# Hybrid decoder layer with routed experts: the rows of the last two experts added by one-hot products instead of by scatter and load

### Which function is being tuned?

```python
def mixer_sublayer(x, ...):          # 16 heads of three kinds of attention, 512 tokens, width 1024
    ...
    return x + (y @ w_out)

def hierarchical_moe(h, w_gr, b_gr, w_er, b_er, w_gate, w_up, w_down):
    """Top-1 group (weight = group prob) then top-2 experts in that group (renormalised softmax)."""
    g_prob = jax.nn.softmax(hf @ w_gr + b_gr, axis=-1)
    g_w, g_idx = lax.top_k(g_prob, 1)
    ...
    e_val, e_idx = lax.top_k(e_logits, MOE_TOPK)
    e_w = jax.nn.softmax(e_val, axis=-1) * g_w
    ...
    for g in range(N_GROUPS):
        act = jax.nn.silu(gate) * up * combine[:, :, g, :, None]
        y = y + jnp.einsum('bsef,efd->bsd', act, w_down[g])

x = mixer_sublayer(x, ...)
x = x + hierarchical_moe(rms_norm(x, ln2_g[l]), ...)
return rms_norm(x, final_norm_g)
```

### What was edited?

- The rows of the last two experts (`FOLD = 2`) are no longer copied to `y_slot` nor scattered. ScalarE multiplies them by the weights of their slots and rounds them (`round_y`), VectorE makes the low part (`split_y`), and TensorE adds them to the tiles of tokens by products with one-hot matrices, `fold_hot`, one for each of the two experts and each tile (`fold_rows`): 32 products of 128 x 512 in all.
- `fold_hot`, the mask of the rows that are still read from `y_dram` (`kept`, which holds weight or zero) and the diagonals of tiles 2 and 3 are made by VectorE in the first turn of experts, behind its second expert (`prepare_fold`).
- The weights of all rows go to `weight_dram` and are fetched by slot with two indirect transfers, behind the first four experts.
- `y_dram` is filled with `x` ahead of the experts, as rows that were never scattered are now read (times zero).
- SyncE waits for the scatters of the last two experts of the turn before the last only, and GpSimd's loop gathers ahead of the scatter of the expert two places earlier.
- VectorE combines tiles 0 and 1 (was: tile 1), TensorE tiles 2 and 3 (was: 0, 2 and 3). The last expert's product goes to two other banks; the 4 filling products (`TAIL_SPINS`) are gone.

```diff
--- before.py
+++ after.py
@@ -49,7 +49,7 @@
 MIX_BANKS = [5 + m % 3 if m < 4 * TILES else 3 + m % 4 for m in range(6 * TILES)]
 
 K_CUT, Q_CUT = 3, 4
-SUM_TILES, TAIL_SPINS = (0, 2, 3), 4
+SUM_TILES, FOLD = (2, 3), 2
 START_SPINS, GAP_SPINS, END_SPINS = (24, 4, 8, 8), 4, 2
 FIRST_CUT = 4
 
@@ -181,6 +181,8 @@
         dve_tick, pool_tick = sb("dve_tick", [1, UNITS]), sb("pool_tick", [1, 2 * SETS])
         fullest = sb("fullest", [1, 4])
         turns_i = sb("turns_i", [1, 2], I32)
+        weight_at, slot_weight = sb("weight_at", [P, FOLD], I32), sb("slot_weight", [P, FOLD])
+        fold_token, fold_from, kept = sb("fold_token", [P, FOLD]), slot_f, token_low
 
 
 
@@ -222,7 +224,8 @@
         at[0] = 0
         x_slot3 = part(front, D)
         xT = part(front, 2 * WHOLE * P).rearrange("p (r c s) -> p r c s", r=2, c=WHOLE)
-        weight_diag = set0[:, 4 * D:4 * D + TILES * TOPK * P].rearrange("p (t k s) -> p t k s", t=TILES, k=TOPK)
+        fold_hot = sb("fold_hot", [P, FOLD, TILES, P], F32R)
+        weight_diag = [[neg_tri, neg_ones], [before, sb("last_diag", [P, P])]]
         y_slot = wide[:, :].rearrange("p (r d) -> p r d", r=SETS)
         o_flat = o_all[:, :, :].rearrange("p c t -> p (c t)")
         at[0] = 0
@@ -234,6 +237,7 @@
         first_hot = front[:, 2 * D - TILES * P:2 * D].rearrange("p (t s) -> p t s", t=TILES)
         place_hot, place_low, place_high = (part(front, TOPK * TILES * COLS // 2).bitcast(BF16)
                                             .rearrange("p (n s) -> p n s", n=TOPK * TILES) for _ in range(3))
+        y_high, y_low = (set2_low[:, i * FOLD * D:(i + 1) * FOLD * D].rearrange("p (j d) -> p j d", j=FOLD) for i in range(2))
         y_pairs = [set0[:, 0:2 * D], set0[:, 2 * D:4 * D], set1[:, 0:2 * D], set1[:, 2 * D:4 * D]]
 
         bank = [ctx.enter_context(nc.psum_tensor(f"bank{i}", [P, 512], F32)) for i in range(8)]
@@ -242,6 +246,7 @@
 
         h2_dram = nc.dram_tensor("h2_dram", [SEQ, D], F32).ap()
         y_dram = nc.dram_tensor("y_dram", [SEQ * TOPK, D], F32).ap()
+        weight_dram = nc.dram_tensor("weight_dram", [SEQ * TOPK, 1], F32).ap()
 
 
         x_in, gain_in, small_in = [sem(f"x_in{t}") for t in range(TILES)], sem("gain_in"), sem("small_in")
...
@@ -315,7 +322,11 @@
 
         def sum_bank(t, half):
 
-            return bank[{0: (0, 1), 2: (2, 3), 3: (7, 4)}[t][half]]
+            return bank[((0, 1), (3, 4), (5, 6), (7, 2))[t][half]]
+
+        def y_bank(j, half):
+
+            return sum_bank(TILES - FOLD + j, half)
 
         def xT_chunks(lo, hi):
 
@@ -368,6 +379,8 @@
                 load_w(n, 0)
                 sp.wait_ge(w_low[0], n + 1)
                 load_w(n, 2)
+            for k in range(TOPK):
+                sp.dma_start(y_dram[k * SEQ:(k + 1) * SEQ, :], x).then_inc(y_made, 16)
             sp.wait_ge(mixed, 4 * TILES)
             load_gu(0, 0)
             load_down(0, 0)
@@ -387,6 +400,10 @@
             load_down(3, 3)
             sp.wait_ge(turns_ready, 1)
             turns = sp.value_load(turns_i[0:1, 0:1], min_val=EXPERT_TURNS, max_val=EXPERT_TURNS * SLOT_TURNS)
+            last = sp.value_load(turns_i[0:1, 1:2], min_val=EXPERT_TURNS - 1, max_val=EXPERT_TURNS * SLOT_TURNS - 1)
+            sp.wait_ge(slots_ready, 1)
+            sp.dma_start(weight_dram.rearrange("(t p k) o -> p k t o", p=P, k=TOPK), weight[:, :, :].unsqueeze(3),
+                         allow_slow_non_contiguous=True).then_inc(weight_stored, 16)
             with sp.Fori(1, turns) as it:
 
                 for b in range(SETS + 1):
@@ -398,8 +415,9 @@
                         load_down((it % EXPERT_TURNS) * SETS + (b - 1), b - 1)
 
 
+            scatters = [sp.to_reg(turns * 16), sp.to_reg(last * 16)]
             for b in range(SETS):
-                sp.wait_ge(scattered[b], turns * 16)
+                sp.wait_ge(scattered[b], scatters[b >= SETS - FOLD])
             for t in range(TILES):
                 sp.dma_start(y_pairs[t], y_dram[t * P * TOPK:(t + 1) * P * TOPK, :]
                              .rearrange("(p k) d -> p (k d)", k=TOPK)).then_inc(y_in[t], 16)
@@ -463,6 +481,7 @@
             pool.wait_ge(h2_stored, 16 * TILES)
             pool.wait_ge(turns_ready, 1)
             turns = pool.value_load(turns_i[0:1, 0:1], min_val=EXPERT_TURNS, max_val=EXPERT_TURNS * SLOT_TURNS)
+            last = pool.value_load(turns_i[0:1, 1:2], min_val=EXPERT_TURNS - 1, max_val=EXPERT_TURNS * SLOT_TURNS - 1)
             last_token, last_row = pool.to_reg(SEQ - 1), pool.to_reg(SEQ * TOPK - 1)
             pool.wait_ge(slots_ready, 1)
 
@@ -491,12 +510,25 @@
 
             for b in range(1, SETS):
                 gather(0, b)
-            with pool.Fori(0, turns) as it:
-                own.enter(it, 2 * SETS)
+            pool.wait_ge(y_made, 16 * TOPK)
+            for b in range(SETS):
+                pool.wait_ge(xT_done, b + 1)
+                gather(1, b)
+                if b >= FOLD:
+                    scatter(0, b - FOLD)
+            own.step(pool.memset(slot_weight[:, :], 0.0))
+            own.step(pool.tensor_copy(weight_at[:, :], slot_to[:, bass.ds(last * SETS + (SETS - FOLD), FOLD)]))
+            pool.wait_ge(weight_stored, 16)
+            for j in range(FOLD):
+                pool.indirect_dma_start(out=slot_weight[:, j:j + 1], out_offset=None, in_=weight_dram,
+                                        in_offset=bass.IndirectOffsetOnAxis(ap=weight_at[:, j:j + 1].bitcast(U32), axis=0),
+                                        bounds_check=last_row, oob_is_err=False).then_inc(weight_in, 16)
+            with pool.Fori(1, turns) as it:
+                own.enter(it - 1, 2 * SETS)
                 for b in range(SETS):
                     pool.wait_ge(xT_done, it * SETS + b + 1)
                     gather(it + 1, b)
-                    scatter(it, b)
+                    scatter(*((it, b - FOLD) if b >= FOLD else (it - 1, b + FOLD)))
 
 
         @block.tensor
@@ -811,18 +843,19 @@
                 mm.then_inc(actT_done, 1)
 
             def down(it, b, end=False):
+                into = [sum_bank(TILES - 1, half) for half in range(2)] if end else Y
                 pe.wait_ge(actT_ready, it * SETS + b + 1)
                 for c in range(RC):
                     pe.wait_ge(down_ready, it * (RC * SETS) + (b * RC + c + 1))
                     for half in range(2):
-                        if c == 0 and not (isinstance(it, int) and it * SETS + b == 0):
+                        if c == 0 and not end and not (isinstance(it, int) and it * SETS + b == 0):
                             pe.wait_ge((y0_copied, y1_copied)[half], it * SETS + b)
                         cols = slice(half * 512, (half + 1) * 512)
-                        pe.matmul(Y[half][:, :], actT_high[:, b % 2, c, :], down_round(c, end)[:, cols], start=(c == 0), stop=False,
+                        pe.matmul(into[half][:, :], actT_high[:, b % 2, c, :], down_round(c, end)[:, cols], start=(c == 0), stop=False,
                                   skip_group_check=True)
-                        pe.matmul(Y[half][:, :], actT_low[:, b % 2, c, :], down_round(c, end)[:, cols], start=False, stop=False,
+                        pe.matmul(into[half][:, :], actT_low[:, b % 2, c, :], down_round(c, end)[:, cols], start=False, stop=False,
                                   skip_group_check=True)
-                        mm = pe.matmul(Y[half][:, :], actT_high[:, b % 2, c, :], down_rows(b, c, lows)[:, cols], start=False,
+                        mm = pe.matmul(into[half][:, :], actT_high[:, b % 2, c, :], down_rows(b, c, lows)[:, cols], start=False,
                                        stop=(c == RC - 1), skip_group_check=True)
                         if c == RC - 1:
                             mm.then_inc(y_done, 1)
@@ -849,30 +882,46 @@
                 for b in range(SETS):
                     expert_step(it, b)
             turn_act(last, SETS - 1)
-            spin(END_SPINS, bank[7], x_rows[:, 0, 0:512])
+            spin(END_SPINS, bank[7], x_rows[:, TILES - 1, 0:512])
             down(last, SETS - 1, end=True)
 
-            def sum_rows(t, half, part):
-                w, src = (ident[:, :], x_rows[:, t, :]) if part == 0 else \
-                    (weight_diag[:, t, part - 1, :], y_pairs[t][:, (part - 1) * D:part * D])
-                return pe.matmul(sum_bank(t, half)[:, :], w, src[:, half * 512:(half + 1) * 512], start=(part == 0),
-                                 stop=(part == TOPK), skip_group_check=True)
+            def sum_rows(t, parts):
+
+                if TOPK in parts:
+                    pe.wait_ge(kept_ready, 1)
+                    pe.wait_ge(y_in[t], 16)
+                for half in range(2):
+                    for part in parts:
+                        w, src = (ident[:, :], x_rows[:, t, :]) if part == 0 else \
+                            (weight_diag[t - TILES // 2][part - 1][:, :], y_pairs[t][:, (part - 1) * D:part * D])
```

(118 more changed lines are left out.)

### Where does the old version spend its time?

How to read it: one execution, slowest core, us unless ns; L and a number is a source line. 1 busy time by engine, 2 the same in 40 slices (tenths; PEclk the granted TensorE clock), 3 DMA queues, 4 the chain that set the end, 5 groups by cost and what they waited for, 6 DMA issues and landing times.

```text
span 501.6 us, 7395 instructions
## 1 busy us (share of the span) xinstructions
PE 479.3 (96%) x2366; PEld 357.9 (71%) x2366; DVE 336.8 (67%) x737; ACT 277.4 (55%) x554; POOL 101.5 (20%) x151
## 2 busy tenths in 40 slices
PE   7799999999999999999999997999999999999973
PEld 7776676767676767877778866777777777677631
DVE  2848484848484845657634677895985996897435
ACT  4624454545454547856711453775875975976422
POOL 3020000000000001010200003235563574575300
PEclk9999999999999999999999989999999999999998
DMA  7068221212121210100001494899999899751184
GB/s 284 24 195 353 75 77 47 74 51 81 45 80 45 79 46 1 42 2 0 2 0 65 187 344 168 342 422 429 409 419 379 335 401 385 324 192 38 39 334 167
DMA packets 17477, 87.60 MB, mean 175 GB/s; under 512 B 5632, under 2 KB 5760, under 8 KB 12721
## 3 DMA queue, kind: packets, MB, share of 16 engines
q1 hardware_dynamic: 12416, 79.27, 40.9%
q0 software_dynamic: 5040, 8.08, 4.4%
HBM read 85.04 MB, written 12.58 MB: 195 GB/s over the span
## 4 chain that ended last, share of the span: by engine, by line
PE 76%; DVE 9%; issue 4%; DMA 4%; ACT 3%; POOL 1%; SPq 1%; DVEq 0%; ACTq 0%; POOLq 0%
PE bank L529 23%; PE bank L794 4%; PE bank L801 4%; PE bank L799 4%; PE bank L800 4%; PE bank L555 3%; PE bank L653 3%; PE bank L654 3%; PE bank L655 3%; PE bank L566 3%; PE bank L576 3%; PE bank L821 3%; PE bank L825 2%; PE bank L823 2%; PE bank L779 2%
## 5 line engine op out<-in xcount | busy, mean ns | idle before, releaser
L935 ACT ACTIVATE attn<-attn,neg_max 128x128 f32<-128x128 f32 (+3 forms) x48 | 26.6, 557 | 54.0 <-DVE neg_max L1233 54.0
L529 PE MATMUL bank<-hT_high,w_qv_high 128*128 128x512 f32 x128 | 52.2, 408 | 1.0 <-DVE hT_low L1200 0.7
L529 PE MATMUL bank<-hT_low,w_qv_high 128*128 128x512 f32 x128 | 50.1, 391 | 0.0
L529 PE MATMUL bank<-hT_high,w_qv_low 128*128 128x512 f32 x128 | 49.9, 390 | 0.0
L1523 DVE TENSOR_TENSOR set_low<-set,gu_high 128x1024 fp32r<-128x1024 f32 x36 | 43.0, 1220 | 3.2 <-issue 1.4
L460 POOL TENSOR_SCALAR_AFFINE_SELECT wide<-wide 128x128 f32<-128x128 f32 x8 | 4.0, 516 | 184.3 <-ACT wide L1006 184.3
L1079 ACT ACTIVATE gu_high<-set 128x1024 fp32r<-128x1024 f32 x36 | 37.0, 1061 | 4.3 <-PE bank L801 2.2
L799 PE MATMUL bank<-gu_high,xT_high 128*128 128x512 f32 x96 | 38.9, 405 | 0.0
L800 PE MATMUL bank<-gu_high,xT_low 128*128 128x512 f32 x96 | 37.5, 391 | 0.0
L485 POOL COPY scatter_at<-slot_to 128x1 int32 x16 | 19.9, 1242 | 69.5 <-DVE wide L1547 69.5
L1233 DVE CUSTOM_DVE_ANT_0 attn<-bank,attn 128x128 f32<-128x128 f32 (+3 forms) x48 | 21.9, 488 | 16.2 <-issue 15.6
(11 more groups left out here) (260 smaller groups left out, 1208.5 us busy)
## 6 DMA issues: line engine op xcount, KB each, us to landing
set<-w_expert SPq DMA_DIRECT2D x12, 2048.0 KB, 18.9
w_raw<-w_qkv SPq DMA_DIRECT2D x24, 512.0 KB, 3.6
set<-w_expert SPq DMA_DIRECT2D x12, 1024.0 KB, 19.9
attn<-w_expert SPq DMA_DIRECT2D x4, 2048.0 KB, 19.4
mixer_w<-w_out SPq DMA_DIRECT2D x1, 4096.0 KB, 14.0
attn<-w_expert SPq DMA_DIRECT2D x4, 1024.0 KB, 13.7
set<-y_dram SPq DMA_DIRECT2D x4, 1024.0 KB, 7.9
x_rows<-x SPq DMA_DIRECT2D x4, 512.0 KB, 6.1
```

The costliest lines, as they stand in the source:

```text
L529: mm = pe.matmul(dst[:, :], w_split[w][of_w][:, c, :], hT[of_h][:, c, :], start=(c + k == 0), stop=(c == KC - 1 and k == 2))
L935: act.activation(prob[:, u % 4, 0:w], prob[:, u % 4, 0:w], ACT.Exp, bias=neg_max[:, u:u + 1], scale=-1.0, accum_out=den[:, u:u + 1]).then_ ...
```

### What were the times without the change?

| | |
|---|---|
| time, median of 3 runs | 502.88 us (502.54 to 505.67) |
| profiled execution, time | 503.35 us |
| profiled execution, span | 501.6 us |
| granted TensorE clock, mean | 0.992 of full |
| busy: TensorE, VectorE, ScalarE, GpSimd | 479.3, 336.8, 277.4, 101.5 us |
| chain that ended last, by engine | PE 76%, DVE 9%, issue 4%, DMA 4%, ACT 3% |
| moved by DMA | 87.60 MB, mean 175 GB/s |
| load of a tile's pairs of rows (`set<-y_dram`) | 4 of 1024 KB, 7.9 us to landing |

### What was predicted before the run?

TensorE was taken to bound the kernel up to the tail, where a chain of waits sets the end and VectorE becomes the path. 502.9 - 7.6 (tail) + 0.3 (VectorE work) = 495.6 us, range 493.8 to 498.0.

### What happened to the run time?

The kernel now needs 1.0% less time.

The changed kernel takes 499.54 us (median of 8 runs, 497.04 to 500.70), the kernel before 503.57 us (median of 8). The ratio is 0.9896 with a 95% interval of 0.9873 to 0.9918: about 1% faster, 4.0 us, where 7.3 us were forecast; the time lies above the range that was forecast (493.8 to 498.0). The profiled execution took 500.70 us, the longest of the 8; its span is 499.0 us. One run further down, of 509.12 us, is of a slower state into which some executions fall, and the ratios and intervals leave it out.

The account below looks back on a forecast made before the run.

Parts of the forecast that it names:

- The scatter of the last expert, the load behind it and TensorE's wait for it leave the path: Tail: loads start near 464.1, tiles land from 469 to 477, mostly under the last product; whole tail gain 7.6 us.
- VectorE is the path of the new tail: Tail: VectorE's combinations, split and adds end at 479.5, four normalisations near 491.0; TensorE folds tile 3 by about 484.
- The work in turn 0 costs 0.3 us: First turn of experts: 2.8 us of VectorE work for one-hot and diagonals, 15 us slack in 110; charged 0.3 us.
- The weight store clogs the queue of the experts' weights: Weight loads: 4-byte store and fetch clog queue, TensorE waits about 11 us for second turn, giving 507 us; slower 0.03.

### Why was the prediction right in direction and wrong in size?

The forecast was a gain of 7.3 us; the measured one is 4.0 us. In the two profiles the tail gives 5.26 us (7.6 were forecast) and the experts take back 1.42 (0.3 were forecast), which leaves 3.84 us.

- *The scatter of the last expert, the load behind it and TensorE's wait for it leave the path.* Right. The loads are issued 7.6 us before the last product ends, and the stretch from that end to VectorE's last write falls from 26.90 to 21.64 us, by 5.26 us. This is the main cause of the measured outcome: the changed kernel is faster because the last experts' rows no longer travel to memory and back in the tail.

- *VectorE is the path of the new tail, and TensorE has folded tile 3 (added its last rows) by 484 us, some 12 us behind the last product and ahead of need.* Wrong; this is the step that failed, and it is a mis-sized term: TensorE's work in the tail. The forecast's tail was 491.0 - 471.7 = 19.3 us; it measured 21.64. The sums of tiles 2 and 3 are 12 products in exact float32, and each is two instructions at a spacing of 0.43 us. The forecast's 12 us fit one instruction for each (12 x 0.43 + 32 one-hot products x 0.23 = 12.5 us). The trace of the kernel before showed it: its two weighted rows of three tiles are 12 products in the program,

```profile
L858 PE MATMUL bank<-set x24: 592/592/697, 481.7 to 493.1; 128*128 128x512 f32 x24
```

  (duration min/median/max in ns, which overlap; first and last start) and 24 instructions in the trace, while a product of rounded float32 is one instruction at a spacing of 0.23 us. So TensorE's tail is 24 x 0.43 + 30 x 0.23 = 17.2 us up to the first half of tile 3, and the chain of the changed kernel shows these 17.2 us without a gap. VectorE idles 2.36 us for it, the 2.3 us that the tail misses. Without the four products of tile 3's stored rows (3.43 us) the tail of the profiled execution fell to 19.19 us and the idle time vanished, though the median time of ten runs stayed at 499.61 us; with tile 2 moved to VectorE the tail was 21.96 us and VectorE was the path. The two engines are almost in balance: VectorE's own way through the tail is only some 2.4 us shorter than TensorE's.

- *The work in turn 0 costs 0.3 us, as VectorE has slack, and the transfers cost nothing.* Too low: the experts took 164.99 us instead of 163.57, with one wait of 1.6 us of TensorE behind VectorE. Two things meet. ScalarE waits 2.9 us for the third expert's weights, and VectorE, behind ScalarE, then has 2.7 us of preparation to do. Two kernels without the weight store and its fetches differ in the place of the preparation alone: with it behind the second expert TensorE waits 1.09 us and the experts take 164.30 us, with it two experts on they take 163.33 us, though ScalarE is still 2.6 us late. And with the preparation in its place but the weights only 1.4 us late, as they were when two gathers were held back, TensorE's wait was 0.3 us and the experts took 163.50 us. So neither the preparation nor the late weights had a price of its own; they cost where they meet. An average slack of 15 us in 110 is no place for 2.7 us at one point behind a late load. With the preparation moved and the store kept, a wait of 2.15 us for the next turn's weights came instead.

- Why the third expert's weights are late stays open. GpSimd, no longer held by a scatter, gathers rows for turn 1 some 17 to 20 us sooner than before, in the stretch in which these weights are on their way. With these gathers held back ScalarE's wait was 1.4 us instead of 2.9, in one run; but with the preparation moved and the gathers as early it had no such wait in the profiled execution.

- *The weight store clogs the queue of the experts' weights.* This was named as the way to a slower kernel, at 507 us. The mechanism is real, the size was not: the 1024 elements of 4 bytes held the next load on SyncE's queue at issue for 12.78 us (0.35 us without them), and TensorE waited 0 to 2.7 us for the late weights in turn 1, not 11. The load after it went out 6.7 us later than without the store, and most of that was swallowed before TensorE needed the weights. The Trainium skill, page "DMA: Bandwidth & Descriptors", section "Rules for kernel authors", says that a non-contiguous last dimension becomes one descriptor per element. The traces agree: the queue of SyncE's transfers moved 13552 packets with the store and 12512 without it, 1040 more for 1024 elements.

- The rest is the router, where the start of the experts moves by up to 2.8 us from run to run, 1.2 us against the changed kernel in the two profiles compared here. It goes with the granted clock from 298 to 300 us: 0.50 in the four profiles that start the experts at 308.85 us or later, 0.81 to 1.00 in the four that start them at 308.11 or sooner. Nothing here shows it to be an effect of the change.

Left open: how much the early gathers and how much the held issue add to the wait in turn 1, which came in three of the four profiles with both and never where one of them was away (one profile each with the gathers held back and with the store left out, and one with the store left out and the preparation moved). All of these waits are read from one execution of each kernel, and they vary: the third expert's weights were 2.9 us late in the changed kernel and on time in the variant with the later preparation, whose code is the same up to there. The fill of `y_dram` was not tried by itself; it landed 11 to 16 us after its issue at 201 us, and between 250 and 270 us DMA was idle.

### What carries over to other kernels?

When a transfer leaves the end of a chain, add up each remaining engine by itself, in instructions as the trace counts them and not as the program does: here TensorE and VectorE were within 2.4 us of each other, and the forecast of TensorE's part was some 5 us short. Work that is moved to an earlier stage should be put where the engine's wait is measured, not where its average share is low; and when a wait is taken from an issuing engine, look at what it now issues sooner and whose data that may delay. A small table is better stored in long runs, or behind the last load that matters; neither was tried here.

### What was unexpected of the hardware?

- A DMA issue can be the wait: SyncE's instruction for a load of 2 MB took 12.78, 13.00, 12.20, 10.42 and 10.28 us behind a store of 1024 elements of 4 bytes in five profiles, and 0.35 us without the store. The store itself needed 20.5 to 26.0 us from issue to landing.
- While those elements drained, DMA was 96% busy and moved 235 GB/s from 330 to 340 us; without the store it moved 435 GB/s.
- The length of the stretch at the lower clock level in the router differs between executions of the same code: from 298 to 300 us the granted clock was 0.50 in the changed kernel and 1.00 in its variant with the later gathers, whose code is the same up to there.
- A wait can cost more than its length. TensorE, idle for 2.15 us until 351.12 us in the variant with the later preparation, was granted 0.50 from 352 to 355 us. But behind a wait of 2.72 us at the same place in the variant with tile 2 on VectorE, the granted clock stayed at 1.00.
